# Two-block fp32 transformer on one core: attention products that end on 256 columns, folded sums of squares, one lone matmul

## The chip, the core and the metric

The kernel runs on one core of one Trainium2 chip. The metric is device time in microseconds (us): the median of several executions. The profile is one execution taken by the hardware profiler; its times count from the span's start.

## What is computed

Two transformer blocks over a sequence of 256 positions and 2048 features, all in fp32. The first has two layers: stick-breaking attention with 16 heads, then latent attention with rotary terms; each layer ends in a normalized residual update with a gated per-layer embedding. The second block has differential attention and a short convolution side by side, then a gated feed-forward of width 5632. Ten times a sum of squares over the features is needed for a root mean square norm:

```python
def rms_norm(x, g):
    xf = x.astype(jnp.float32)
    y = xf * lax.rsqrt(jnp.mean(xf * xf, axis=-1, keepdims=True) + RMS_EPS)
    return (y * g.astype(jnp.float32)).astype(x.dtype)

def residual_update(x, out, g_post, p_i, w_pp, w_pg):
    x = x + rms_norm(out, g_post)
    return x + (p_i @ w_pp) * jax.nn.sigmoid(x @ w_pg)
...
    x = x + rms_norm_2(mix, norm_mix_post[l])
    hn = rms_norm_2(x, norm_ffn_pre[l])
    f = (jax.nn.silu(hn @ w_gate[l]) * (hn @ w_up[l])) @ w_down[l]
    x = x + rms_norm_2(f, norm_ffn_post[l])
```

## The kernel before

The activations lie feature-major in SBUF: a tile is 128 features by 256 positions. Every large product is computed in three parts from operands split in two fp32r halves (high and low). SyncE loads a chunk of weights (1024 columns) into RAW, three slots; ScalarE copies its high half to WH, VectorE subtracts and writes the low half to WL, four slots each; then TensorE multiplies. A chunk of weights can be loaded into a slot of RAW only when the low half of the chunk three before it has been written. In most products one pair of matmuls does a tile: WH against both halves of the activations (512 columns), then WL against the high half (256 columns). The attention products, the transposes and the sums of squares are plain fp32 matmuls. In the trace each plain fp32 matmul is two records, each with a weight load of its own; they are called passes here.

The order of work is written by a planner, `ordered`: it emits a list of steps, and every engine walks through this list in order and does its share of each step. Dense chunks form the backbone; behind each half chunk the planner takes a step from a foreground queue (fg) or a background queue (bg). Nothing is reordered later: an engine that waits for a semaphore holds up all that stands behind it on that engine.

The names that matter here:

- A norm of the name pre0, post0, kv, ckv, cq, post1, mixpre, conv, mixpost or ffnpre gathers its squares in ACC, a tile of 128 x 2 x 256 (two halves, of even and odd feature tiles). ScalarE squares two feature tiles into SQ (step `square`, or within `next` and `conv`), and VectorE adds SQ to ACC (`addsq`, or within the same steps). The last addition has the index LASTSQ.
- The step `ones` lets TensorE multiply a matrix of ones with both halves of ACC (two matmuls of 256 columns into one PSUM region), which sums over the partitions. For mixpost the last SQ stays apart (APART) and is multiplied directly, in two further matmuls.
- The step `rstd` takes the logarithm of that sum on ScalarE (SQ<-ps in the trace), then an exponential, and VectorE improves the result in a Newton step of four short instructions. The result, RS or RSX, scales what follows.
- `a_scores` computes the transposed scores of two heads of the first attention: per head one matmul of 256 columns (keys 0 to 127) and one of 128 columns (keys 128 to 255, queries 128 to 255). `pv` multiplies the weights with the values in the same two shapes, for all three attentions.
- The feed-forward runs over eleven groups fg0 to fg10 (gate) and fu0 to fu10 (up); group 6 opens its second part.

Of the kernel before, what the change touches and what calls it, by code (L numbers as in the profile page):

```python
# [13 lines left out]
ALU = mybir.AluOpType  # L14
# [3 lines left out]
P = 128  # L18
S = 256
# [207 lines left out]
def build(nc, a, cst, onehot, gains, lams, out):  # L227
    ctx = ExitStack()
    with ctx:
# [106 lines left out]
        def tiles(t, c):  # L336
            return t[:, c:c + 2, :]

        def ordered(total):
# [368 lines left out]
            for part, (f0, f1) in enumerate(((0, 6), (6, 11))):  # L710
                for f in range(max(f0, 1), f1):
                    g = Group(f"fg{f}", wg, 512 * f, 4, K16, H, ("h3",), dst=SG, norm="ffnpre", silu=True,
                              war=(("up", f - 1),))
                    pl.dense(g)
                    pl.need(("up", f - 1, 1))
                    pl.evict(g)
                    g = Group(f"fu{f}", wu, 512 * f, 4, K16, H, ("h3",), tmp=True, norm="ffnpre",
                              war=(("up", f - 1),))
                    pl.dense(g)
                    pl.evict(g)  # L720
                    up(f, f0)
                if part == 0:
                    for m in range(4):
                        g = Group(f"dn0_{m}", wdn, 512 * m, 4, list(range(24)), ACTS, ("a", 0), natural=True,
                                  dst=T2[:, :, 512 * m:512 * m + 512])
                        pl.dense(g)
                        pl.evict(g)
                    acts_war = pl.last_chunk()
# [6 lines left out]
            for m in range(4):  # L735
# [3 lines left out]
                for b in g.banks:  # L739
# [7 lines left out]
        plan = ordered(n_chunks)  # L747
        steps, groups, chunks = plan.steps, plan.groups, plan.chunks

        LASTSQ = {"pre0": 7, "post0": 7, "kv": 7, "ckv": 1, "cq": 1, "post1": 7, "mixpre": 7, "conv": 3,  # L750
                  "mixpost": 7, "ffnpre": 7}
        NDIM = {"ckv": 512, "cq": 512, "conv": 1024}
        INRSX = ("pre0", "kv", "mixpre", "ffnpre")
        XHIGH = {"post0": O, "post1": O, "mixpost": H}

# [28 lines left out]
        def tensor_engine(e):  # L784
            pe = Waits(e)

            def mm(o, l, r, start=False):
                return e.matmul(o, l, r, start=start, stop=True, skip_group_check=True)  # L788
# [55 lines left out]
            def pv(kind, slot, vi, nb, p):  # L844
                for j in range(nb):
                    vc = (vi + j) * P
                    mm(ps[:, 6 + j, 0:S], Vn[slot][:, 0, vc:vc + P], F1[:, j, 0:S], True)
                    m = mm(ps[:, 6 + j, P:S], Vn[slot][:, 1, vc:vc + P], F1[:, j, S:384])
                m.then_inc(*ev(attended, ("pv", kind, p)))

            def turn(j):
# [4 lines left out]
            for kind, *args in steps:  # L856
# [13 lines left out]
                elif kind == "ones":  # L870
# [1 line left out]
                    i = LASTSQ[norm]  # L872
                    apart = (norm, i) in APART
                    pe.wait_ge(at(*war) if war else None, at("in", "cst"), at("acc", norm, i - apart))
                    mm(ps[:, b, 0:S], C["ones"], ACC[:, 0, :], True)
                    m = mm(ps[:, b, 0:S], C["ones"], ACC[:, 1, :])
                    if apart:

                        pe.wait_ge(at("sq", norm, i))
                        mm(ps[:, b, 0:S], C["ones"], SQ[:, 0, :])  # L880
                        m = mm(ps[:, b, 0:S], C["ones"], SQ[:, 1, :])
                    m.then_inc(*ev(summed_sq, ("ones", norm)))
                elif kind == "rcols":
                    norm, war = args
                    pe.wait_ge(at(*war) if war else None, at("rs", norm))
# [20 lines left out]
                elif kind == "a_scores":  # L906
# [2 lines left out]
                    pe.wait_ge(at(*w6), at(*w7), at("ready", f"q{p // 2}", p % 2), at("ready", f"k{p // 2}", p % 2))  # L909
                    for j in range(2):  # L910
                        q, k = qT[s][:, i0 + j, :], kT[s][:, i0 + j, :]
                        mm(ps[:, 6 + j, 0:S], k[:, 0:P], q, True)
                        m = mm(ps[:, 6 + j, S:384], k[:, P:S], q[:, P:S])
                    m.then_inc(*ev(attended, ("scores", "A", p)))
                elif kind == "a_cum":
                    p, = args
# [325 lines left out]
        def vector_engine(e):  # L1242
            dv = Waits(e)

            def tt(o, x, y, op):
                return e.tensor_tensor(o, x, y, op)  # L1246
# [17 lines left out]
            def low_of(dst, c, name, n, *events):  # L1264
# [3 lines left out]
                            dst[:, c + j, 0:S].bitcast(F32), ALU.mult, ALU.subtract)  # L1268
                m.then_inc(*ev(x_low, *events))

            def softmax_max(b0, n, scale, p, kind):
                dv.wait_ge(now(dve_att))
                e.tensor_reduce(SM[:, 0:n], ps[:, b0:b0 + n, 0:P], AX.X, ALU.max)
                e.tensor_reduce(SM[:, 2:2 + n], ps[:, b0:b0 + n, P:384], AX.X, ALU.max).then_inc(*ev(dve_att))
                dv.wait_ge(now(dve_att))
                ts(SM[:, 4:8], SM[:, 0:4], -scale, ALU.mult).then_inc(*ev(dve_att, ("negmax", kind, p)))
# [7 lines left out]
            for kind, *args in steps:  # L1284
# [49 lines left out]
                elif kind == "addsq":  # L1334
                    norm, i = args
                    dv.wait_ge(at("sq", norm, i), at("acc", norm, i - 1))
                    tt(ACC[:, :, :], ACC[:, :, :], SQ[:, :, :], ALU.add).then_inc(*ev(added, ("acc", norm, i)))
                elif kind == "rstd":
                    norm, b = args
                    rs = normed(norm)  # L1340
# [165 lines left out]
                elif kind == "next":  # L1506
# [5 lines left out]
                    low_of(H, c, name, 2, (h_, c), (h_, c + 1))  # L1512
                    if i:
                        dv.wait_ge(at("sq", name, i), at("acc", name, i - 1))
                        tt(ACC[:, :, :], ACC[:, :, :], SQ[:, :, :], ALU.add).then_inc(*ev(added, ("acc", name, i)))
                elif kind == "hb":
                    c, war = args
                    dv.wait_ge(at("xhi", "hb", c))
# [54 lines left out]
                elif kind == "conv":  # L1573
# [4 lines left out]
                    tt(c2, c2, TMPG[n_][:, :, :], ALU.mult).then_inc(*ev(added, ("cmix", m_, n_), ("conv", m_, n_)))  # L1578
                    if i:
                        dv.wait_ge(at("sq", "conv", i), at("acc", "conv", i - 1))  # L1580
                        tt(ACC[:, :, :], ACC[:, :, :], SQ[:, :, :], ALU.add).then_inc(*ev(added, ("acc", "conv", i)))
                elif kind == "cnorm":
                    c, war = args
                    tm = TMP[c // 2 % 2]
# [205 lines left out]
```

## Time and profile before

| | |
|---|---|
| median of 3 runs | 2262.48 us (2262.12 to 2266.06) |
| the profiled execution | 2257.75 us, of which its span 2256.0 us |
| TensorE (PE) busy | 2213.1 us, 98% of the span |
| weight loads (PEld) busy | 1891.6 us, 84% |
| VectorE (DVE) busy | 1378.0 us, 61% |
| ScalarE (ACT) busy | 1155.6 us, 51% |
| chain that ended last | PE 86%, DVE 6%, DMA 4%, ACT 3% |
| mean granted TensorE clock | 0.993 |

TensorE is busy nearly always, and four fifths of the chain that ended last lie on it. Where the chain leaves it, the chain passes through VectorE, ScalarE or a weight transfer, and there TensorE's own work doesn't set the time. The chain of waits is therefore read stretch by stretch, and beside it the timeline of TensorE: a wait stands in square brackets behind an instruction, with the engine that ended it.

### The profile page before, as it was taken

To read this page: it belongs to the slowest core of one execution; us is meant where nothing else is said; L and a number is where in the kernel's file an instruction comes from. 1 tells how busy PE (TensorE), PEld (TensorE's weight loads), DVE (VectorE), ACT (ScalarE), POOL (GpSimd) and SP (SyncE) were. 2 spreads that over 40 slices of the span, in tenths; PEclk is the share of its full clock that TensorE was granted. 3 is DMA by queue.
4 is the path that set the end of the run, shared out by engine and by line. 5 is a ranking of instruction groups with operands and counts; after the bars stand their busy time and mean duration, and the time that the engine had idled before them with its cause. 6 is when DMAs were issued, how large, how long until landed. Compare 5 with 4: busy or idle time off the path is not lost.

```text
span 2256.0 us, 29284 instructions
## 1 busy us (share of the span) xinstructions
PE 2213.1 (98%) x12076; PEld 1891.6 (84%) x12076; DVE 1378.0 (61%) x1731; ACT 1155.6 (51%) x1510; POOL 8.9 (0%) x20
## 2 busy tenths in 40 slices
PE   7999999999999999999999999989999999999997
PEld 6888888888888888888887888878888888888886
DVE  6555545557777565577657686577565544555644
ACT  5455454555665555566544443556444444444443
POOL 0000000000000000000000000000000000000000
PEclk9999999999999999999999999999999999999999
DMA  6555555455555444555654445545656556555654
GB/s 220 169 166 159 180 165 181 144 189 189 183 165 179 139 123 160 179 189 182 204 161 143 156 150 168 172 155 179 203 179 201 191 196 193 181 187 187 203 179 151
DMA packets 228677, 394.57 MB, mean 175 GB/s; under 512 B 24921, under 2 KB 50146, under 8 KB 228416
## 3 DMA queue, kind: packets, MB, share of 16 engines
q1 hardware_dynamic: 227312, 389.40, 53.7%
q0 software_dynamic: 800, 2.45, 0.3%
q8 instruction: 95, 1.56, 0.3%
q10 hardware_dynamic: 432, 0.85, 0.1%
q14 instruction: 38, 0.31, 0.0%
HBM read 390.55 MB, written 2.11 MB: 174 GB/s over the span
## 4 chain that ended last, share of the span: by engine, by line
PE 86%; DVE 6%; DMA 4%; ACT 3%; issue 1%; DVEq 0%; SPq 0%; ACTq 0%
PE ps L788 85%; DVE WL L1246 2%; ACT WH L1008 1%; DMA RAW<-in_w_out_b 1%; ACT T L1008 1%; PE ps L792 1%; DVE T L1246 1%; DMA RAW<-in_w_ple_gate 1%; ACT SQ L1008 1%; DMA RAW<-in_w_ple_proj 0%; DMA RAW<-in_w_out 0%; DMA XN<-in_x 0%; DMA RAW<-in_w_dkv 0%; DVE CT L1249 0%; DVE TMP L1246 0%
## 5 line engine op out<-in xcount | busy, mean ns | idle before, releaser
L1246 DVE TENSOR_TENSOR WL<-RAW,WH 128x1024 fp32r<-128x1024 f32 x734 | 890.0, 1222 | 499.3 <-ACT WH L1008 496.9
L1008 ACT ACTIVATE WH<-RAW 128x1024 fp32r<-128x1024 f32 x734 | 772.2, 1057 | 758.1 <-PE ps L788 334.1
L788 PE MATMUL ps<-H,WH 128*128 128x512 f32 x3152 | 1122.2, 400 | 9.7 <-DVE H L1249 4.8
L788 PE MATMUL ps<-H,WL 128*128 128x256 f32 x3152 | 885.9, 281 | 0.0
L788 PEld LDWEIGHTS ps<-H,WH 128*128 128x128 f32 x3152 | 594.6, 189 | 150.9 <-issue 5.2
L788 PEld LDWEIGHTS ps<-H,WL 128*128 128x128 f32 x3152 | 598.7, 190 | 0.8
L788 PE MATMUL ps<-O,WH 128*128 128x512 f32 x1344 | 478.6, 400 | 4.3 <-DVE O L1246 3.1
L788 PE MATMUL ps<-O,WL 128*128 128x256 f32 x1344 | 377.2, 281 | 0.0
L788 PEld LDWEIGHTS ps<-O,WH 128*128 128x128 f32 x1344 | 253.8, 189 | 68.2 <-issue 4.8
L788 PEld LDWEIGHTS ps<-O,WL 128*128 128x128 f32 x1344 | 255.1, 190 | 0.1
L788 PE MATMUL ps<-WH,ACTS 128*128 128x512 f32 x704 | 218.2, 390 | 0.0
L788 PEld LDWEIGHTS ps<-WH,ACTS 128*128 128x128 f32 x704 | 132.2, 188 | 27.4
L788 PE MATMUL ps<-WL,ACTS 128*128 128x512 f32 x352 | 137.1, 389 | 0.0
L788 PE MATMUL ps<-WH,H 128*128 128x512 f32 x384 | 122.0, 393 | 0.0
L788 PEld LDWEIGHTS ps<-WH,H 128*128 128x128 f32 x384 | 72.1, 188 | 15.7 <-issue 0.6
L788 PEld LDWEIGHTS ps<-WL,ACTS 128*128 128x128 f32 x352 | 66.1, 188 | 13.5
L788 PE MATMUL ps<-WL,H 128*128 128x512 f32 x192 | 74.8, 390 | 0.0
L1246 DVE TENSOR_TENSOR T<-ps,T 128x512 f32<-128x512 f32 x48 | 31.9, 689 | 58.6 <-ACT T L1008 44.0
L788 PE MATMUL ps<-CQ,WH 128*128 128x256 f32 (+1 forms) x224 | 58.3, 336 | 0.0
L1021 ACT ACTIVATE F<-ps,SM 128x128 f32<-128x128 f32 x64 | 26.0, 420 | 59.4 <-DVE SM L1253 59.4
L1246 DVE TENSOR_TENSOR ACC<-ACC,SQ 128x512 f32<-128x512 f32 x53 | 36.6, 690 | 25.1 <-ACT SQ L1008 24.9
L788 PE MATMUL ps<-CQ,WL 128*128 128x256 f32 x160 | 45.1, 282 | 0.0
(203 smaller groups left out, 1390.0 us busy)
## 6 DMA issues: line engine op xcount, KB each, us to landing
RAW<-in_w_in_a SPq DMA_DIRECT2D x128, 512.0 KB, 3.8
RAW<-in_w_in SPq DMA_DIRECT2D x96, 512.0 KB, 3.7
RAW<-in_w_gate SPq DMA_DIRECT2D x88, 512.0 KB, 4.4
RAW<-in_w_up SPq DMA_DIRECT2D x88, 512.0 KB, 4.4
RAW<-in_w_down SPq DMA_DIRECT2D x88, 512.0 KB, 4.6
RAW<-in_w_ple_gate SPq DMA_DIRECT2D x64, 512.0 KB, 4.5
RAW<-in_w_in_b SPq DMA_DIRECT2D x40, 512.0 KB, 3.6
RAW<-in_w_out_a SPq DMA_DIRECT2D x32, 512.0 KB, 4.1
```

Of the source, the lines that this page charges most:

```text
L788: return e.matmul(o, l, r, start=start, stop=True, skip_group_check=True)
L792: return e.transpose(o, i, idn)
L1008: return e.activation(o, i, f, **kw)
L1021: m = e.activation(F2[:, j, c0:c1], ps[:, b0 + j, c0:c1], ACT.Exp, bias=SM[:, 4 + cc:5 + cc], scale=scale, accum_out=SM[:, 8 + cc:9 + cc])
L1246: return e.tensor_tensor(o, x, y, op)
```

## The change

Three edits. In `a_scores` and `pv` the two matmuls of a head swap places, so that the 128-column one comes first and the 256-column one last. At nine of the ten norms VectorE adds the second half of ACC to the first right behind the last addition (a new instruction of 128 x 256, signal `folded`), and the step `ones` is one matmul in place of two; mixpost stays as it was. In the feed-forward, a single plain fp32 matmul of 256 columns (ones by the cosine table, into PSUM bank 7, read by nobody) stands after the first half chunk of group fg6.

```diff
             def pv(kind, slot, vi, nb, p):
                 for j in range(nb):
                     vc = (vi + j) * P
-                    mm(ps[:, 6 + j, 0:S], Vn[slot][:, 0, vc:vc + P], F1[:, j, 0:S], True)
-                    m = mm(ps[:, 6 + j, P:S], Vn[slot][:, 1, vc:vc + P], F1[:, j, S:384])
+                    mm(ps[:, 6 + j, P:S], Vn[slot][:, 1, vc:vc + P], F1[:, j, S:384], True)
+                    m = mm(ps[:, 6 + j, 0:S], Vn[slot][:, 0, vc:vc + P], F1[:, j, 0:S])
                 m.then_inc(*ev(attended, ("pv", kind, p)))
...
                     pe.wait_ge(at(*war) if war else None, at("in", "cst"), at("acc", norm, i - apart))
-                    mm(ps[:, b, 0:S], C["ones"], ACC[:, 0, :], True)
-                    m = mm(ps[:, b, 0:S], C["ones"], ACC[:, 1, :])
-                    if apart:
+                    if not apart:
+                        pe.wait_ge(at("folded", norm))
+                        mm(ps[:, b, 0:S], C["ones"], ACC[:, 0, :], True).then_inc(*ev(summed_sq, ("ones", norm)))
+                    else:
+                        mm(ps[:, b, 0:S], C["ones"], ACC[:, 0, :], True)
+                        mm(ps[:, b, 0:S], C["ones"], ACC[:, 1, :])
 
                         pe.wait_ge(at("sq", norm, i))
                         mm(ps[:, b, 0:S], C["ones"], SQ[:, 0, :])
-                        m = mm(ps[:, b, 0:S], C["ones"], SQ[:, 1, :])
-                    m.then_inc(*ev(summed_sq, ("ones", norm)))
+                        mm(ps[:, b, 0:S], C["ones"], SQ[:, 1, :]).then_inc(*ev(summed_sq, ("ones", norm)))
+                elif kind == "lone":
+                    pe.wait_ge(at(*args[0]))
+                    mm(ps[:, 7, 0:S], C["ones"], C["cos"], True).then_inc(*ev(summed_sq, ("lone",)))
...
+            def sum_squares(norm, i):
+
+                tt(ACC[:, :, :], ACC[:, :, :], SQ[:, :, :], ALU.add).then_inc(*ev(added, ("acc", norm, i)))
+                if i == LASTSQ[norm] and (norm, i) not in APART:
+                    dv.wait_ge(now(added))
+                    tt(ACC[:, 0, :], ACC[:, 0, :], ACC[:, 1, :], ALU.add).then_inc(*ev(added, ("folded", norm)))
+
```

On VectorE, around the last addition of the norm conv, there stands before (CT are the convolution's tiles, TMPG a scratch tile):

```order
L1246 TENSOR_TENSOR ACC<-ACC,SQ 128x512
L1246 TENSOR_TENSOR CT_68<-CT_68,TMPG_110 128x512
L1246 TENSOR_TENSOR ACC<-ACC,SQ 128x512
L1246 TENSOR_TENSOR WL<-RAW,WH 128x1024 x2
L1254 TENSOR_SCALAR SQ<-ps 128x256
L1249 SCALAR_TENSOR_TENSOR SQ<-RS 128x256
```

and now:

```order
L1253 TENSOR_TENSOR ACC<-ACC,SQ 128x512
L1253 TENSOR_TENSOR CT_68<-CT_68,TMPG_110 128x512
L1253 TENSOR_TENSOR ACC<-ACC,SQ 128x512
L1253 TENSOR_TENSOR ACC<-ACC 128x256
L1253 TENSOR_TENSOR WL<-RAW,WH 128x1024 x2
L1261 TENSOR_SCALAR SQ<-ps 128x256
L1256 SCALAR_TENSOR_TENSOR SQ<-RS 128x256
```

One short addition has come between the last sum and the two low halves of weights that stood right behind it. On TensorE, at the step `ones` of the same norm, before:

```order
L788 MATMUL ps<-O,WL 128x256
L788 MATMUL ps<-ACC,CS 128x256 x2
L788 MATMUL ps<-O,WH 128x512
L788 MATMUL ps<-O,WL 128x256
L788 MATMUL ps<-O,WH 128x512
```

and now:

```order
L790 MATMUL ps<-O,WL 128x256
L790 MATMUL ps<-ACC,CS 128x256
L790 MATMUL ps<-O,WH 128x512
L790 MATMUL ps<-O,WL 128x256
L790 MATMUL ps<-O,WH 128x512
```

The step has kept its place between the same chunks, with one matmul where two were. On TensorE, at the first product with the values (F holds the attention weights, Vn the values), before:

```order
L788 MATMUL ps<-H,WL 128x256
L788 MATMUL ps<-F_106,Vn_56 128x256
L788 MATMUL ps<-F_106,Vn_56 128x128
L788 MATMUL ps<-F_106,Vn_56 128x256
L788 MATMUL ps<-F_106,Vn_56 128x128
L788 MATMUL ps<-H,WH 128x512
```

and now:

```order
L790 MATMUL ps<-H,WL 128x256
L790 MATMUL ps<-F_106,Vn_56 128x128
L790 MATMUL ps<-F_106,Vn_56 128x256
L790 MATMUL ps<-F_106,Vn_56 128x128
L790 MATMUL ps<-F_106,Vn_56 128x256
L790 MATMUL ps<-H,WH 128x512
```

The same four matmuls stand in the same place; within each head the two have swapped.

## Rows read from the trace of the kernel before

**Rows 1.** Chain that ended last, around pre0: start us, us, what.

```profile
39.94 23.06 PE ps L788 x132
```

**Rows 2.** The same chain around mixpre.

```profile
1059.39 44.85 PE ps L788 x252
```

**Rows 3.** The same chain behind mixpost, ffnpre and group fg6 included.

```profile
1503.29 629.94 PE ps L788 x3408
```

**Rows 4.** Timeline of TensorE at pre0's sum: start us, us, engine, line, operation.

```profile
61.85 0.28 PE L788 MATMUL ps<-H,WL 128*128 128x256 f32 x1
...
63.06 0.28 PE L788 MATMUL ps<-H,WL 128*128 128x256 f32 x1
...
63.41 0.28 PE L788 MATMUL ps<-H,WL 128*128 128x256 f32 x1
```

**Rows 5.** Timeline of TensorE at a sum that is a single matmul already.

```profile
1172.76 0.28 PE L788 MATMUL ps<-H,WL 128*128 128x256 f32 x1
...
1173.54 0.28 PE L788 MATMUL ps<-H,WL 128*128 128x256 f32 x1
```

**Rows 6.** Timeline of VectorE behind the norm conv's last addition.

```profile
1403.23 0.69 DVE L1246 TENSOR_TENSOR ACC<-ACC,SQ 128x512 f32<-128x512 f32 x1 [0.70 <-ACT SQ L1008]
1403.84 2.35 DVE L1246 TENSOR_TENSOR WL<-RAW,WH 128x1024 fp32r<-128x1024 f32 x2
...
1407.09 0.42 DVE L1246 TENSOR_TENSOR SQ<-SQ 128x256 f32<-128x256 f32 x1
1407.55 0.42 DVE L1249 SCALAR_TENSOR_TENSOR RS<-SQ,RS 128x256 f32<-128x256 f32 x1
```

**Rows 7.** Timeline of TensorE at the first product with the values.

```profile
108.61 0.28 PE L788 MATMUL ps<-H,WL 128*128 128x256 f32 x1
108.73 1.47 PE L788 MATMUL ps<-F,Vn 128*128 128x256 f32 x8
...
110.27 0.28 PE L788 MATMUL ps<-H,WL 128*128 128x256 f32 x1
```

**Rows 8.** From the page: a group of weight loads, busy us, mean ns of one, idle before.

```profile
L788 PEld LDWEIGHTS ps<-H,WH 128*128 128x128 f32 x3152 | 594.6, 189 | 150.9 <-issue 5.2
```

**Rows 9.** Timeline of TensorE at post0's sum.

```profile
516.68 1.03 PE L788 MATMUL ps<-ACC,CS 128*128 128x256 f32 x4
```

**Rows 10.** Timeline of ScalarE at the same place.

```profile
516.83 1.05 ACT L1008 ACTIVATE WH<-RAW 128x1024 fp32r<-128x1024 f32 x1
517.78 0.47 ACT L1008 ACTIVATE SQ<-ps,EPS 128x256 f32<-128x256 f32 x1
```

**Rows 11.** Timeline of TensorE at kv's sum.

```profile
626.24 1.03 PE L788 MATMUL ps<-ACC,CS 128*128 128x256 f32 x4
```

**Rows 12.** Timeline of ScalarE at kv's sum.

```profile
628.68 0.47 ACT L1008 ACTIVATE SQ<-ps,EPS 128x256 f32<-128x256 f32 x1
```

**Rows 13.** Timeline of TensorE at ckv's sum.

```profile
645.20 2.08 PE L788 MATMUL ps<-ACC,CS 128*128 128x256 f32 x4 [2.17 <-DVE ACC L1246]
```

**Rows 14.** Timeline of TensorE at cq's sum.

```profile
676.85 1.10 PE L788 MATMUL ps<-ACC,CS 128*128 128x256 f32 x4
```

**Rows 15.** Timeline of TensorE at the end of that chain.

```profile
1413.98 0.77 PE L788 MATMUL ps<-O,WH 128*128 128x512 f32 x1 [3.05 <-DVE O L1246]
```

**Rows 16.** Chain that ended last behind conv's last addition.

```profile
1403.92 1.14 DVE WL L1246
...
1405.08 5.02 DMA RAW<-in_w_out
```

**Rows 17.** Busy time by stretch: us, then per engine busy (instructions); behind them PEclk, DMA share, GB/s.

```profile
645.20:648.60 3.40, 3.40 (x9) 2.85 (x10) 3.35 (x5) 3.17 (x8) 0.00 (x0) 0.50 0.34 80
...
1406.40:1409.80 3.40, 3.40 (x22) 2.97 (x21) 3.23 (x7) 0.00 (x0) 0.00 (x0) 1.00 0.87 290
...
1416.60:1420.00 3.40, 3.40 (x13) 2.92 (x12) 2.29 (x4) 0.47 (x1) 0.00 (x0) 0.50 0.74 233
...
1184.50:1187.90 3.40, 1.89 (x12) 1.40 (x11) 1.93 (x4) 2.87 (x9) 0.00 (x0) 1.00 0.00 0
```

More of the change, by code:

```diff
@@ L337, in tiles @@
             return t[:, c:c + 2, :]
+        LASTSQ = {"pre0": 7, "post0": 7, "kv": 7, "ckv": 1, "cq": 1, "post1": 7, "mixpre": 7, "conv": 3,
+                  "mixpost": 7, "ffnpre": 7}
+        NDIM = {"ckv": 512, "cq": 512, "conv": 1024}
         def ordered(total):
@@ L713, in ordered @@
                               war=(("up", f - 1),))
+                    if f == 6:
+                        pl.bg.append(task(do("lone", bank=[7], frees=[(7, ("lone",))])))
                     pl.dense(g)
@@ L748, in build @@
         steps, groups, chunks = plan.steps, plan.groups, plan.chunks
-        LASTSQ = {"pre0": 7, "post0": 7, "kv": 7, "ckv": 1, "cq": 1, "post1": 7, "mixpre": 7, "conv": 3,
-                  "mixpost": 7, "ffnpre": 7}
-        NDIM = {"ckv": 512, "cq": 512, "conv": 1024}
         INRSX = ("pre0", "kv", "mixpre", "ffnpre")
@@ L911, in tensor_engine @@
                         q, k = qT[s][:, i0 + j, :], kT[s][:, i0 + j, :]
-                        mm(ps[:, 6 + j, 0:S], k[:, 0:P], q, True)
-                        m = mm(ps[:, 6 + j, S:384], k[:, P:S], q[:, P:S])
+                        mm(ps[:, 6 + j, S:384], k[:, P:S], q[:, P:S], True)
+                        m = mm(ps[:, 6 + j, 0:S], k[:, 0:P], q)
                     m.then_inc(*ev(attended, ("scores", "A", p)))
@@ L1336, in vector_engine @@
                     dv.wait_ge(at("sq", norm, i), at("acc", norm, i - 1))
-                    tt(ACC[:, :, :], ACC[:, :, :], SQ[:, :, :], ALU.add).then_inc(*ev(added, ("acc", norm, i)))
+                    sum_squares(norm, i)
                 elif kind == "rstd":
@@ L1514, in vector_engine @@
                         dv.wait_ge(at("sq", name, i), at("acc", name, i - 1))
-                        tt(ACC[:, :, :], ACC[:, :, :], SQ[:, :, :], ALU.add).then_inc(*ev(added, ("acc", name, i)))
+                        sum_squares(name, i)
                 elif kind == "hb":
@@ L1580, in vector_engine @@
                         dv.wait_ge(at("sq", "conv", i), at("acc", "conv", i - 1))
-                        tt(ACC[:, :, :], ACC[:, :, :], SQ[:, :, :], ALU.add).then_inc(*ev(added, ("acc", "conv", i)))
+                        sum_squares("conv", i)
                 elif kind == "cnorm":
```

## Prediction

> **What bounds the kernel now.** I first read the page: TensorE is busy for 98% of the span and carries 86% of the chain that ended last, so a matmul that is taken away is worth its own length wherever that chain runs over TensorE, and nothing where it runs beside it. Nine matmuls go, one comes, and nine short instructions come on VectorE. The question at each of these places is therefore which engine the chain lies on. I read the chain of waits around each of the ten sums, then the timeline of TensorE, ScalarE or VectorE there. In the first stretch the reader sees one long piece on TensorE that holds pre0's sum [rows 1], and the same for mixpre [rows 2] and for all that stands behind mixpost up to 2133 us, ffnpre and group fg6 included [rows 3]. At the other places TensorE waits soon after the sum, or at it, for another engine.
>
> **Price of one sum's matmul.** Between two WL matmuls of neighbouring tiles there are 63.41 - 63.06 = 0.35 us in full flow. With pre0's sum between them there are 63.06 - 61.85 = 1.21 us [rows 4]. The two matmuls of the sum so cost 0.86 us, 0.43 each. The trace has a sum that is one matmul already: 1173.54 - 1172.76 = 0.78 us, less 0.35, which is again 0.43 [rows 5]. So a lone matmul of 256 columns pays no extra for being alone, and the one that is taken away and the one that is added have the same price, 0.43 us.
>
> **Price of the fold.** An instruction of 128 x 256 takes 0.42 us on VectorE, and one that waits for the one before it starts 0.04 us behind its end (1407.55 against 1407.09 + 0.42) [rows 6]. The fold is thus ready 0.46 us after the last addition has ended. What stands behind it on VectorE now starts 0.09 us before that end (1403.84 against 1403.23 + 0.69) [rows 6]; it will start 0.09 us before the end of the fold, so 0.46 us later too.
>
> **Part by part.** (1) The swap in the attention products. There are 32 such steps (eight of scores, eight of values in each of the first two attentions, eight in the third). At the first of the values the WL matmuls stand 110.27 - 108.61 = 1.66 us apart [rows 7], so its four matmuls cost 1.31 us: eight passes, four of 256 and four of 128 columns. A pass of 256 columns is 0.43 / 2 = 0.215 us [rows 5], which leaves (1.31 - 0.86) / 4 = 0.11 us for one of 128 columns, just over half. Nothing is left over for what stands behind the last, short pass, so no weight load is exposed there, and a long last pass has nothing to hide. I take 0. The bounds: a weight load could be exposed behind a short pass by at most 0.19 - 0.11 = 0.08 us (the mean duration of a load is 189 ns [rows 8]), which gives 32 x 0.08 = 2.6 us of gain; a loss is as large at most, if the load exposed were to move to the front of the group.
>
> (2) pre0, mixpre and ffnpre: the chain is on TensorE [rows 1 to 3], the last addition has ended early enough before the sum begins for the fold to fit in between, and what follows on VectorE has slack. Each gives 0.43 us: -1.29 us.
>
> (3) post0 and post1 (the same pattern twice). The sum ends at 516.68 + 1.03 = 517.71 us [rows 9], and ScalarE comes to the logarithm at 517.78 us, straight after a high half of weights that it began at 516.83 us [rows 10]. ScalarE is in a row of copies; it cannot begin earlier if the sum is ready 0.43 us earlier. From there the chain goes over VectorE to the activations for which TensorE waits 6 us later. TensorE arrives there 0.43 us earlier and waits 0.43 us longer: 0. The bounds: -0.43 us each if the chain follows after all.
>
> (4) kv. The sum ends at 626.24 + 1.03 = 627.27 us [rows 11]; ScalarE takes it up at 628.68 us [rows 12]. The chain here is one of transfers, splits and updates up to the wait of ckv. So 0, and TensorE waits the 0.43 us longer at ckv; bounds -0.43 and 0.
>
> (5) ckv, cq: TensorE waits for the last addition itself. At ckv it has waited 2.17 us for it [rows 13]; at cq it begins straight behind it [rows 14]. The fold comes into this wait with 0.46 us and one matmul goes with 0.43 us: +0.03 us each, +0.06 us. With the matmul counted at ckv's own clock (four passes in 2.08 us against 1.10 us at cq) the bound below is -0.5 us.
>
> (6) conv. Here TensorE waits for the addition too, but its own time doesn't count: 10 us later it waits 3.05 us for O [rows 15]. The chain to that wait runs from the last addition over the low half of weights that stands behind it on VectorE, the transfer that may then start into RAW (5.02 us), and on over the split to the normalized O [rows 16]. All of it stands behind the fold, and the removed matmul is off it: +0.46 us. It costs nothing if the transfer lands no later for a later issue; the bound is 0 to +0.46.
>
> (7) The lone matmul stands within a piece of the chain on TensorE [rows 3]: +0.43 us [rows 5]. Nobody reads it, and bank 7 is free there.
>
> The sum: -1.29 + 0 + 0 + 0.06 + 0.46 + 0.43 = -0.34 us. The profiled execution took 2257.75 us, so this gives 2257.4 us; it lies 4.7 us below the median of the runs shown, and against the median the same sum gives 2262.48 - 0.34 = 2262.1 us. A measurement of this kernel can tell about 0.2% from no change, which is 4.5 us.
>
> **The rivals.** A. All nine removals pay, and the folds hide: -9 x 0.43 + 0.43 = -3.4 us, 2259.0 us. For it speaks that TensorE is busy for 98% of the span; against it, that the chain leaves TensorE at six of the nine places [rows 9 to 16].
>
> B, on the other side. The clock. Behind the wait of 2.17 us at ckv TensorE runs a stretch at 0.50 of its clock (1.2 GHz in place of 2.4), and behind the wait of 3.05 us at conv a longer one, in which 13 matmuls are done in 3.4 us where 22 of the same kind are done at 1.00: (22 - 13) / 22 x 3.4 = 1.4 us lost [rows 13, 15, 17]. By (4) and (5) the wait at ckv becomes 2.17 + 0.43 + 0.46 = 3.06 us, as long as conv's is now; conv's becomes 3.05 + 0.43 = 3.5 us. If each of the two draws one more such stretch, the change costs 2 x 1.4 - 0.34 = +2.5 us, 2264.9 us; with one of them, +1.1 us. It decides from a wait somewhere between 2.17 and 3.05 us. To be slower by more than 4.5 us it takes two further stretches, such as at 1184.5 us, where TensorE stands for 1.5 us and the clock is still 1.00 [rows 17]. The Trainium skill ("TensorE: Matmul & The Clock Gate", section "HAM oscillation — how this bites in real kernels") says that a TensorE that waits for long between pieces of work takes up the next piece at the lower clock; by that rule the lengthened waits are the risk. The trace agrees at 645 us and at 1414 us.
>
> C. The swap pays as in (1): -2.6 us on top of the sum, 2259.5 us; with A, 2256.4 us. Against it stands the sum of the passes in [rows 7], to within 0.01 us. The Trainium skill (the same page, section "LDWEIGHTS (loading the stationary operand)") has a load take the number of columns over 1.2 in ns, 107 ns here by an estimate; by that figure a pass of 0.11 us covers it and this rival is worth nothing.
>
> D. The folds also delay a chain at post0, post1 and kv, where low halves of weights stand behind the addition: 3 x 0.46 = 1.4 us more, +1.0 us, 2263.5 us. Against it: the last chain runs there over ScalarE, which does not wait for VectorE at that moment.
>
> **How the numbers follow.** The forecast 0.57; A 0.13; B 0.12 (0.04 of it with two or more further stretches, about +5 us); D 0.06; C alone 0.04 and with A 0.03; one half-clock stretch fewer than before, by the same mechanism as B, 0.05. The forecast's own range is the sum with its bounds in (3) to (6): from -0.34 - 0.86 - 0.43 - 0.5 - 0.46 = -2.6 us to -0.3 us, and since the runs of one kernel spread over 4 us, some 2 us to either side. The range from 2258.5 to 2265.8 us takes in A, B with two stretches and D. Faster by over 0.2% (below 2258.0 us): C with A and part of A and of the clock's gain, 0.08. Slower by over 0.2% (above 2267.0 us): the far part of B, 0.06. Within it: 0.86.
>
> **What would show it.** In the profile after: the WL matmuls around a sum 0.78 us apart at pre0, mixpre and ffnpre, 1.66 us still at the values; ScalarE's logarithm at post0 again straight behind a copy, with TensorE's wait for O about 0.4 us longer; at ckv a wait of about 3.1 us; at conv the low half of weights 0.46 us later behind the addition, and a wait of about 3.5 us for O. Against ckv's half-clock stretch rival B is read directly. The prediction would be wrong if the chain at post0, post1 or kv turned out to wait for the sum, if the half-clock stretches changed in number, or if the tail behind a long last pass were shorter than behind a short one.

## The result, and the profile after

The changed kernel takes 2255.98 us (median of six runs, 2253.36 to 2259.17); the kernel before, run again beside it, takes 2265.06 us (six runs, 2262.12 to 2268.61). The ratio is 0.9965, with a 95% interval of 0.9953 to 0.9977: faster, by 0.35%. The forecast was 2262.1 us, no difference that can be told, and the time lies below its range (2258.5 to 2265.8 us).

The two profiled executions do not show this gain as a whole: before's took 2257.75 us, below all six of the runs just named, and after's took 2259.11 us, near the top of its own (span 2257.3 us, mean granted clock 0.995; before 0.993). So a difference of two spans says nothing here; stretches of the two traces, laid side by side, do.

The page of the profile after: busy time with shares of the span and instructions, and the chain that ended last.

```profile
PE 2207.5 (98%) x12060; PEld 1884.6 (83%) x12060; DVE 1382.3 (61%) x1740; ACT 1156.2 (51%) x1510; POOL 8.9 (0%) x20
...
PE 77%; DVE 11%; DMA 6%; ACT 4%; issue 1%; SPq 0%; DVEq 0%; ACTq 0%
```

TensorE still bounds the kernel. I went through the places of the forecast first. Timeline of TensorE after (start us, us, engine, line, operation), at pre0's sum, at the first product with the values, and at ckv's sum:

```profile
62.49 0.28 PE L790 MATMUL ps<-H,WL 128*128 128x256 f32 x1
62.61 0.59 PE L790 MATMUL ps<-ACC,CS 128*128 128x256 f32 x2
...
63.27 0.28 PE L790 MATMUL ps<-H,WL 128*128 128x256 f32 x1
...
108.67 0.28 PE L790 MATMUL ps<-H,WL 128*128 128x256 f32 x1
108.79 1.47 PE L790 MATMUL ps<-F,Vn 128*128 128x128 f32 x8
110.33 0.28 PE L790 MATMUL ps<-H,WL 128*128 128x256 f32 x1
...
644.41 0.67 PE L790 MATMUL ps<-ACC,CS 128*128 128x256 f32 x2 [3.12 <-DVE ACC L1253]
```

The WL matmuls on both sides of pre0's sum now lie 63.27 - 62.49 = 0.78 us apart, where it was 1.21 us [rows 4]: 0.43 us gone, as forecast. The values product takes 110.33 - 108.67 = 1.66 us with its short pass first, as it did with it last [rows 7]. ckv waits 3.12 us, forecast 3.06. At post0 ScalarE still goes from a copy straight to the logarithm, as in [rows 10]; timeline of ScalarE after:

```profile
514.66 1.05 ACT L1015 ACTIVATE WH<-RAW 128x1024 fp32r<-128x1024 f32 x1
515.61 0.47 ACT L1015 ACTIVATE SQ<-ps,EPS 128x256 f32<-128x256 f32 x1
```

What the forecast had left out stands between these places. Most of the kernel is a dense row of pairs, one WL matmul (256 columns) and one WH matmul (512 columns). Busy time by stretch, of the kernel before: us, then per engine busy (instructions), behind them PEclk, DMA share, GB/s.

```profile
142.00:167.00 25.00, 25.00 (x144) 21.68 (x143) 13.95 (x14) 10.43 (x12) 0.00 (x0) 1.00 0.54 171
...
1610.00:1760.00 150.00, 150.00 (x868) 132.39 (x867) 89.53 (x95) 72.85 (x82) 0.00 (x0) 1.00 0.60 188
...
1920.00:2120.00 200.00, 200.00 (x1134) 173.58 (x1133) 117.24 (x123) 94.98 (x107) 0.00 (x0) 1.00 0.58 185
```

The same stretches after:

```profile
142.00:167.00 25.00, 25.00 (x147) 21.86 (x146) 13.76 (x14) 10.87 (x12) 0.00 (x0) 1.00 0.58 174
...
1610.00:1760.00 150.00, 150.00 (x851) 130.06 (x850) 88.09 (x93) 71.51 (x81) 0.00 (x0) 1.00 0.62 186
...
1920.00:2120.00 200.00, 200.00 (x1155) 176.34 (x1154) 118.59 (x124) 96.00 (x108) 0.00 (x0) 1.00 0.64 189
```

TensorE is busy without a gap in all six rows, the granted clock is 1.00 in all six, and still the number of matmuls done in the same time differs by 2%. Behind the swapped values product (142 us) and behind the lone matmul (1920 us) more are done than before; behind ffnpre (1610 us) fewer. From the longest two: 400 / 1134 = 353 ns a pair against 400 / 1155 = 346 ns, and 300 / 868 = 346 ns against 300 / 851 = 353 ns. There are two paces, and a row of pairs has one or the other. At one pair the rows of the timeline, rounded to 0.01 us, show hardly anything (0.35 and 0.36 us between WL matmuls); only many pairs do.

In the unrounded starts I took, pair by pair, the mean distance over the six or so pairs around it: it lies at about 346.7 or 353.3 ns, 6.6 ns apart. A pair above 350 ns I call slow. A row of pairs keeps its pace until something interrupts it (plain fp32 matmuls, or a wait of TensorE), and has the same or the other behind it; in the fourteen traces of this case only three rows change their pace in their middle. In before's trace 2695 of 4565 pairs are slow. 1000 pairs are worth 6.6 us, which is close to the whole gain of 7.9 us (0.35% of 2265.06 us). **Theory P** was therefore: the change pays by the pace at which the pairs behind its edits run, and not by the matmuls that it takes away or moves.

### The profile page after: what moved, and what is told of

The parts are those of the page before. It is cut to its first block, busy times and chain, and to the rows that moved or that the text cites. A ratio compares the mean times of both kernels' runs of the same rounds, so it can differ in the third digit from the quotient of the medians.

```text
span 2257.3 us, 29264 instructions
## 1 busy us (share of the span) xinstructions
PE 2207.5 (98%) x12060; PEld 1884.6 (83%) x12060; DVE 1382.3 (61%) x1740; ACT 1156.2 (51%) x1510; POOL 8.9 (0%) x20
## 4 chain that ended last, share of the span: by engine, by line
PE 77%; DVE 11%; DMA 6%; ACT 4%; issue 1%; SPq 0%; DVEq 0%; ACTq 0%
PE ps L790 77%; DVE WL L1253 4%; DMA RAW<-in_w_ple_gate 2%; ACT WH L1015 1%; DVE TMP L1253 1%; DVE xT L1253 1%; PE ps L794 1%; DMA RAW<-in_w_out_a 1%; DMA RAW<-in_w_out 1%; ACT T L1015 1%; ACT SQ L1015 1%; DVE T L1253 1%; DMA RAW<-in_w_dkv 1%; DVE ACC L1253 0%; DVE H L1256 0%
## 5 line engine op out<-in xcount | busy, mean ns | idle before, releaser
L790 PEld LDWEIGHTS ps<-WL,ACTS 128*128 128x128 f32 x352 | 66.1, 188 | 13.7
```

## Experiments

All ratios are to the kernel before, run beside them on the same chip (medians 2264.73, 2260.21 and 2262.52 us in the three groups). The first four runs take the change apart.

**The swap alone.**

```diff
-                    mm(ps[:, 6 + j, 0:S], Vn[slot][:, 0, vc:vc + P], F1[:, j, 0:S], True)
-                    m = mm(ps[:, 6 + j, P:S], Vn[slot][:, 1, vc:vc + P], F1[:, j, S:384])
+                    mm(ps[:, 6 + j, P:S], Vn[slot][:, 1, vc:vc + P], F1[:, j, S:384], True)
+                    m = mm(ps[:, 6 + j, 0:S], Vn[slot][:, 0, vc:vc + P], F1[:, j, 0:S])
...
-                        mm(ps[:, 6 + j, 0:S], k[:, 0:P], q, True)
-                        m = mm(ps[:, 6 + j, S:384], k[:, P:S], q[:, P:S])
+                        mm(ps[:, 6 + j, S:384], k[:, P:S], q[:, P:S], True)
+                        m = mm(ps[:, 6 + j, 0:S], k[:, 0:P], q)
```

> The kernel before with the swap alone. Theory P (pace): the dense pairs of WH and WL run at one of two paces, 347 or 353 ns a pair, and the last plain fp32 pass before a dense stretch decides which one holds. Behind a product with the values that ends on 128 columns all 15 stretches of the trace before run at 353 ns, behind one that ends on 256 columns 11 of 15 of the trace after run at 347 ns. So 0.0067 us for each of some 300 to 500 pairs between 93 and 437 us: 2 to 3.5 us faster, with the pace visible in the profile. Rival F (my forecast): the swap is worth nothing, 0 within 0.5 us. Rival L (an exposed weight load behind a short pass): 2.6 us faster, but with the values' own stretch shorter than 1.66 us.

2259.42 us, 0.9978 (0.9968 to 0.9989): faster by 5.0 us. The stretch at 142 us, behind a values product:

```profile
142.00:167.00 25.00, 25.00 (x146) 21.87 (x145) 13.95 (x14) 10.91 (x12) 0.00 (x0) 1.00 0.57 174
240.00:265.00 25.00, 25.00 (x146) 21.86 (x145) 13.95 (x14) 10.91 (x12) 0.00 (x0) 1.00 0.57 177
```

146 matmuls where before has 144. The step that the forecast set at 0 is worth 5.0 us (2.5 to 7.2 us) by itself. The clock does not explain it: averaged over the runs the granted clock was 0.9951 with the swap and 0.9949 in the kernel before beside it, and 0.0002 x 2260 = 0.5 us.

**The folds alone** (`sum_squares` and the single matmul in `ones`, no swap, no lone matmul).

```diff
-                    mm(ps[:, b, 0:S], C["ones"], ACC[:, 0, :], True)
-                    m = mm(ps[:, b, 0:S], C["ones"], ACC[:, 1, :])
+                    if not apart:
+                        pe.wait_ge(at("folded", norm))
+                        mm(ps[:, b, 0:S], C["ones"], ACC[:, 0, :], True).then_inc(*ev(summed_sq, ("ones", norm)))
...
+                if i == LASTSQ[norm] and (norm, i) not in APART:
+                    dv.wait_ge(now(added))
+                    tt(ACC[:, 0, :], ACC[:, 0, :], ACC[:, 1, :], ALU.add).then_inc(*ev(added, ("folded", norm)))
```

> The kernel before with the folded sums alone. Forecast F: -1.29 us at pre0, mixpre, ffnpre, +0.06 at ckv and cq, +0.46 at conv, so -0.8 us. Theory P: the same, plus whatever pace the sums leave behind; the long stretch behind ffnpre (671 pairs up to 1773 us) is worth 4.5 us, so -0.8 us with 4.5 us to either side. Rival A (all removals pay): -3.9 us with the pace unchanged.

2262.15 us, 0.9994 (0.9984 to 1.0004): no difference that can be told, as the forecast's steps (2) to (6) add up to (-0.77 us). Its stretch behind ffnpre is slow, as after's is:

```profile
1610.00:1760.00 150.00, 150.00 (x851) 130.13 (x851) 87.88 (x92) 70.64 (x79) 0.00 (x0) 1.00 0.62 189
```

**The lone matmul alone.**

```diff
+                    if f == 6:
+                        pl.bg.append(task(do("lone", f, bank=[7], frees=[(7, ("lone", f))])))
...
+                elif kind == "lone":
+                    pe.wait_ge(at(*args[1]))
+                    mm(ps[:, 7, 0:S], C["ones"], C["cos"], True).then_inc(*ev(summed_sq, ("lone", args[0])))
```

> The kernel before with the lone matmul in group fg6 alone. Forecast F: +0.43 us. Theory P: it switches the 640 pairs behind it (1904 to 2130 us) from 353 to 347 ns, -4.2 + 0.43 = -3.8 us, and the profile shows 347 ns there.

2258.86 us, 0.9978 (0.9969 to 0.9987): one matmul whose result nobody reads makes the kernel 5.0 us faster. Behind it:

```profile
1920.00:2120.00 200.00, 200.00 (x1156) 176.34 (x1155) 118.33 (x124) 95.61 (x108) 0.00 (x0) 1.00 0.63 188
```

The row of pairs goes on to 2130 us at this pace, some 640 pairs: 640 x 6.6 ns = 4.2 us, less the 0.43 us of the matmul itself, gives 3.8 us, inside the interval (2.9 to 7.0 us). (The mean granted clock, 0.9953 against 0.9949, could give 0.9 us at most.) But the same trace is slow behind ffnpre, where before's is fast:

```profile
1610.00:1760.00 150.00, 150.00 (x851) 130.06 (x850) 87.61 (x92) 71.74 (x81) 0.00 (x0) 1.00 0.62 185
```

Up to 1904 us the two kernels hold the same instructions, so the pace there differs from one execution to the next. Over the whole trace this run has 2695 - 2487 = 208 slow pairs fewer than before's, 1.4 us: the 3.8 us are read from the one stretch, not from the count.

**The changed kernel again**, beside them.

> The changed kernel once more, on the chip of the other three. Its time less that of the kernel before should be the sum of the three parts if they are independent: by F -0.3 us, by P about -8 us. Its profile shows whether the stretch behind ffnpre (1558 to 1778 us) runs at 353 ns in every execution, as in the first profile, or changes from one execution to the next.

2256.09 us, 0.9963 (0.9949 to 0.9976). The stretch behind a values product, fast in the first trace of this kernel, is slow in this one:

```profile
142.00:167.00 25.00, 25.00 (x143) 21.73 (x142) 13.90 (x14) 10.53 (x11) 0.00 (x0) 1.00 0.56 172
```

So a product that ends on 256 columns makes the fast pace frequent there and not certain. The three parts alone add up to -0.22 - 0.06 - 0.22 = -0.50%, together they give -0.37%; the intervals allow both.

The next four ask whether it is the interruption or its form that counts, and whether more is to be had. **A lone matmul of 128 columns** in the same place:

```diff
+                    mm(ps[:, 7, 0:P], C["ones"], C["cos"][:, 0:P], True).then_inc(*ev(summed_sq, ("lone", args[0])))
```

> The kernel before with a lone matmul in group fg6, of 128 columns in place of 256. If the columns of the last plain pass decide the pace (a product with the values that ends on 128 columns left 353 ns behind it in all 45 stretches of three traces), the 640 pairs behind it stay at 353 ns and the change costs 0.2 us. If any interruption will do, they run at 347 ns and it gains 4 us, as with 256 columns.

2262.70 us, 1.0007 (0.9998 to 1.0016). Behind it:

```profile
1920.00:2120.00 200.00, 200.00 (x1134) 173.53 (x1133) 116.90 (x123) 94.23 (x106) 0.00 (x0) 1.00 0.60 183
```

**Two matmuls of 256 columns** there:

```diff
+                    mm(ps[:, 7, 0:S], C["ones"], C["cos"], True)
+                    mm(ps[:, 7, 0:S], C["ones"], C["sin"]).then_inc(*ev(summed_sq, ("lone", args[0])))
```

> The kernel before with two matmuls of 256 columns into one region in group fg6, as a sum had before the change. If the last pass decides: 347 ns behind it, -4.2 + 0.86 = -3.4 us. If the number of passes decides too (behind sums of four passes the pace was 347 ns in about half of the cases, behind sums of two in most): 353 ns, +0.9 us.

2257.25 us, 0.9983 (0.9974 to 0.9992). Behind them:

```profile
1920.00:2120.00 200.00, 200.00 (x1157) 176.34 (x1156) 119.06 (x124) 96.75 (x109) 0.00 (x0) 1.00 0.62 188
```

So the interruption alone does nothing: with 128 columns the pairs behind stay slow and the kernel takes as long as before, with one or two matmuls of 256 columns they run fast and it gains (two of 256 against one of 128: 2257.25 - 2262.70 = -5.5 us). The place is the same, the work around it too. In the fourteen traces of this case the stretch from 1920 to 2120 us holds 1155 to 1157 matmuls in the ten with a plain matmul of 256 columns (one or two) in fg6, and 1133 to 1135 in the four without. At this place, then, the form of what stands in front sets the pace behind. One thing no run tells apart: in all ten the few pairs in front of it were slow (353.3 ns), so 256 columns may set the fast pace or may only change the pace that was there.

**The changed kernel with a second lone matmul in fg2** (`if f in (2, 6)`), to mend the slow stretch behind ffnpre:

```diff
-                    if f == 6:
+                    if f in (2, 6):
```

> The changed kernel with a second lone matmul, in group fg2. The stretch from 1558 to 1778 us (623 pairs) ran at 353 ns in both profiles of the changed kernel. If the lone matmul sets the pace anew, the part of it behind fg2, some 450 pairs, goes to 347 ns: 450 x 0.0067 = 3.0 us less 0.43, 2.6 us faster than the changed kernel, about 0.9951 of the kernel before. By the forecast's view: 0.43 us slower than the changed kernel.

2252.62 us, 0.9967 (0.9955 to 0.9979). By theory P about 0.9951 was expected; this is the ratio of the changed kernel, which did not run beside it. The stretch is fast again:

```profile
1610.00:1760.00 150.00, 150.00 (x867) 131.18 (x866) 89.88 (x94) 72.64 (x82) 0.00 (x0) 1.00 0.63 190
```

**Two more of them**, early in each of the output projections of the first two attention layers (at 441 and 913 us):

```diff
+                pl.bg.append(task(do("lone", norm, bank=[7], frees=[(7, ("lone", norm))])))
```

> The same with two more lone matmuls, in the output products of the first and the second attention layer (slow stretches of 158 pairs from 464 us and of some 240 pairs from 893 us in three of four traces). Theory P: up to 0.0067 x 300 - 0.86 = 1.1 us more than with two. Rival: TensorE waits a little later for another engine there (post0, post1), and the gain goes into that wait, so 0.86 us slower or no change.

2251.66 us, 0.9963 (0.9950 to 0.9976). The pairs behind all four lone matmuls are fast, but the ratio is that of the changed kernel: a second miss. The last group of runs put these side by side, first **the changed kernel a third time**:

> The changed kernel, as the reference of this group: about 0.9963 of the kernel before. If the fold delays VectorE there, TensorE again pauses for a low half of weights near 1556 us and the 623 pairs behind run at 353 ns.

2255.86 us, 0.9966 (0.9954 to 0.9979). Behind ffnpre it is slow once more:

```profile
1610.00:1760.00 150.00, 150.00 (x851) 129.99 (x851) 88.75 (x93) 71.70 (x81) 0.00 (x0) 1.00 0.61 185
```

**The second lone matmul in fg2**, again:

> The changed kernel with a second lone matmul, in group fg2, beside the changed kernel on one chip: 506 pairs behind it at 347 ns in place of 353, 3.4 us less 0.43: 2.9 us faster than the changed kernel (0.9950 of the kernel before). By the forecast: 0.43 us slower than it.

2255.41 us, 0.9969 (0.9957 to 0.9981). A miss again, where 2.9 us less than the changed kernel were expected: the profile shows the stretch fast,

```profile
1610.00:1760.00 150.00, 150.00 (x867) 131.16 (x867) 89.62 (x94) 73.00 (x83) 0.00 (x0) 1.00 0.62 188
```

and yet the median is the changed kernel's within 0.5 us. **The changed kernel without the fold at ffnpre** (its sum is two matmuls again):

```diff
+                    if norm == "ffnpre":
+                        mm(ps[:, b, 0:S], C["ones"], ACC[:, 0, :], True)
+                        mm(ps[:, b, 0:S], C["ones"], ACC[:, 1, :]).then_inc(*ev(summed_sq, ("ones", norm)))
+                    elif not apart:
...
-                if i == LASTSQ[norm] and (norm, i) not in APART:
+                if i == LASTSQ[norm] and (norm, i) not in APART and norm != "ffnpre":
```

> The changed kernel with the sum of ffnpre as before (two matmuls, no fold). Theory P with the pause: without the fold's 0.46 us on VectorE there is no pause near 1556 us, 670 pairs run at 347 ns, -4.1 + 0.43 = -3.7 us against the changed kernel. The forecast gave the fold 0.43 us of gain there: 0.43 us slower.

2254.37 us, 0.9963 (0.9950 to 0.9976): 1.5 us below the changed kernel where 3.7 us were expected, of the right sign but not to be told from it. In its trace no wait comes at 1558 us, and the stretch behind is fast:

```profile
1610.00:1760.00 150.00, 150.00 (x868) 132.25 (x867) 89.98 (x94) 72.58 (x83) 0.00 (x0) 1.00 0.64 189
```

**The swap and two lone matmuls (fg2, fg6), and no fold at all**:

```diff
+                    if f in (2, 6):
+                        pl.bg.append(task(do("lone", f, bank=[7], frees=[(7, ("lone", f))])))
...
-                    mm(ps[:, 6 + j, 0:S], Vn[slot][:, 0, vc:vc + P], F1[:, j, 0:S], True)
-                    m = mm(ps[:, 6 + j, P:S], Vn[slot][:, 1, vc:vc + P], F1[:, j, S:384])
+                    mm(ps[:, 6 + j, P:S], Vn[slot][:, 1, vc:vc + P], F1[:, j, S:384], True)
+                    m = mm(ps[:, 6 + j, 0:S], Vn[slot][:, 0, vc:vc + P], F1[:, j, 0:S])
```

> The kernel before with the swap and the lone matmuls in fg2 and fg6, no folds anywhere. The folds were worth 1.3 us within 2.3 us when alone; so this is slower than the changed kernel with two lone matmuls by the sum of pre0 and mixpre, about 1 us, or equal: 0.9950 to 0.9960 of the kernel before. By the forecast: +0.9 us against the kernel before.

2255.36 us, 0.9970 (0.9959 to 0.9981): the changed kernel's gain without any of its nine folds, though with one lone matmul more. No version here is measurably faster than the changed kernel.

**The traces taken together.** Slow pairs of some 4560, counted as above, and the time of the same execution:

| kernel | slow pairs | us | ratio of the runs |
|---|---|---|---|
| before | 2695 | 2257.75 | 1 |
| changed (three traces) | 2556, 2363, 1980 | 2259.11, 2256.83, 2256.26 | 0.9965, 0.9963, 0.9966 |
| swap alone | 2151 | 2258.57 | 0.9978 |
| folds alone | 3486 | 2264.82 | 0.9994 |
| lone alone | 2487 | 2258.86 | 0.9978 |
| lone of 128 | 2712 | 2262.85 | 1.0007 |
| two of 256 | 2396 | 2255.07 | 0.9983 |
| changed + fg2 (two traces) | 1886, 1617 | 2252.99, 2257.41 | 0.9967, 0.9969 |
| changed + three more | 1907 | 2257.67 | 0.9963 |
| changed, ffnpre unfolded | 1591 | 2254.56 | 0.9963 |
| swap, two lones, no fold | 2205 | 2258.54 | 0.9970 |

Over the fourteen executions the time goes with the count (correlation 0.77), at 4.7 ns for a slow pair by the fitted line; with 6.6 ns taken off for each slow pair the fourteen times lie within 2239.3 to 2246.7 us, where they had spread from 2253.0 to 2264.8. The correlation leans on one trace: without that of the folds alone it is 0.60. The rest, some 7 us, is something that the count does not hold. A part of it is waiting: TensorE's waits, summed over a trace, come to 28.3 us in before's, the least of the fourteen, to 36.3 us in after's, and to 39.0 us at most (correlation with the rest: 0.61). That is why the two profiled executions hide the gain. Less of it is the clock: apart from the last 12 us or so, TensorE ran at 0.50 of its clock for 20.5 us in before's trace, for 13.7 us in after's and for 6.8 to 17.1 us in the others (correlation with the time: 0.18).

What stands in front of a row of pairs, and what pace it then has (rows counted are those long enough to tell; the two first attentions): behind a values product that ends on 128 columns, all 75 of 75 are slow (15 in each trace of before, folds alone, lone alone, lone of 128, two of 256). Behind the same product ending on 256 columns, fast are 11, 10 and 12 of 15 in the changed kernel's traces, 11 of 15 with the swap alone, 12, 12 and 13 of 15 in the changed kernel with a lone matmul in fg2 (two traces) and with ffnpre unfolded, but only 8 of 15 in the two left, with three more lone matmuls and with no fold at all. Behind scores that end on 128 columns 7 of 8 are slow in before; ending on 256, 6 of 8 are fast in the profiled execution of after, all 8 with the swap alone, 5 of 8 in the two just named. Behind lone matmuls of 256 columns (one or two) 16 of 16 rows are fast, all with slow pairs in front. The rule is not whole, though: in the third attention the values product ends on 256 columns in the changed kernel too, and 6 of the 7 rows behind it stay slow; and behind the norms' sums, which all end on 256 columns, 39 of the 56 rows long enough to tell are fast.

## Why the prediction was wrong

**Step (1), the swap, "I take 0": this step failed.** It costed the product by its own length, and that was right: 1.66 us before and after. It did not ask how fast the pairs behind it run. Alone the swap is worth -5.0 us. **Rival C** had a size near it (-2.6 us) but by a weight load left uncovered at the end of the product; since the length there did not change, its mechanism fell. The Trainium skill ("TensorE: Matmul & The Clock Gate", section "LDWEIGHTS (loading the stationary operand)") makes a load 107 ns long by an estimate; the trace has a mean of 189 ns [rows 8], and the measurement decides. Rivals A and C together gave 2256.4 us, within half a microsecond of the result; that is luck, since neither mechanism is there.

**Step (7), the lone matmul, "+0.43 us": this step failed too.** The 0.43 us is there; timeline of TensorE after:

```profile
1910.59 0.28 PE L790 MATMUL ps<-H,WL 128*128 128x256 f32 x1
1910.70 0.59 PE L790 MATMUL ps<-CS 128*128 128x256 f32 x2
1910.95 0.58 PE L790 MATMUL ps<-H,WH 128*128 128x512 f32 x1
1911.37 0.28 PE L790 MATMUL ps<-H,WL 128*128 128x256 f32 x1
...
1912.41 0.28 PE L790 MATMUL ps<-H,WL 128*128 128x256 f32 x1
```

1911.37 - 1910.59 = 0.78 us, less 0.35. But the 640 pairs behind go 6.6 ns faster each, and alone it is worth -5.0 us. By the medians these two steps carry the miss: I had taken a matmul whose result nobody reads for pure cost because the only thing I priced was its own time. The rows to see it by were there: in before's trace the 1610 us stretch does 868 matmuls in 150 us and the 1920 us stretch 1134 in 200 us, the same work at two speeds with the clock at 1.00 and TensorE never idle.

**Step (2), pre0, mixpre, ffnpre at -0.43 us each: at ffnpre this step failed.** The price held at pre0 and mixpre (0.78 us between the WL matmuls where there were 1.21). At ffnpre the forecast had the fold fit in before the sum begins, and gave what follows on VectorE slack; neither holds. Timeline of TensorE at ffnpre's sum, before and then after:

```profile
1539.64 0.28 PE L788 MATMUL ps<-H,WL 128*128 128x256 f32 x1
...
1540.86 0.28 PE L788 MATMUL ps<-H,WL 128*128 128x256 f32 x1
```

```profile
1540.17 0.28 PE L790 MATMUL ps<-H,WL 128*128 128x256 f32 x1
1540.44 0.67 PE L790 MATMUL ps<-ACC,CS 128*128 128x256 f32 x2
...
1541.35 0.28 PE L790 MATMUL ps<-H,WL 128*128 128x256 f32 x1
```

The WL matmuls lie 1541.35 - 1540.17 = 1.18 us apart where there were 1540.86 - 1539.64 = 1.22 us: 0.04 us gained and not 0.43. The fold ends at 1539.87 + 0.42 = 1540.29 us (below), which is when the sum would begin in full flow (0.12 us behind the WL matmul, as at pre0); it begins 0.15 us later. In the three other traces with this fold that have no second lone matmul the distance is 1.15 to 1.30 us. Where the pairs in front are fast, TensorE comes there earlier, and the distance is 1.68 to 1.71 us with the fold (three traces) and 1.64 and 1.69 us without it (two). So the -1.29 us of this step measured -0.90 us.

Behind it VectorE has too little slack as well. Before, TensorE did not wait for the low half of weights that VectorE started at 1555.58 us, 17.20 us behind the start of ffnpre's last addition; after, that start is 1556.83 - 1539.14 = 17.69 us behind it. Timeline of VectorE and of TensorE after:

```profile
1539.14 0.69 DVE L1253 TENSOR_TENSOR ACC<-ACC,SQ 128x512 f32<-128x512 f32 x1 [0.70 <-ACT SQ L1015]
1539.87 0.42 DVE L1253 TENSOR_TENSOR ACC<-ACC 128x256 f32<-128x256 f32 x1
...
1556.83 1.22 DVE L1253 TENSOR_TENSOR WL<-RAW,WH 128x1024 fp32r<-128x1024 f32 x1
```

```profile
1557.65 0.28 PE L790 MATMUL ps<-H,WL 128*128 128x256 f32 x1
1558.10 0.50 PE L790 MATMUL ps<-H,WH 128*128 128x512 f32 x1 [0.17 <-DVE WL L1253]
1558.44 0.28 PE L790 MATMUL ps<-H,WL 128*128 128x256 f32 x1
```

VectorE comes 0.49 us later behind the addition, TensorE waits 0.17 us for a low half, and from there the pairs are slow: 623 of them, 623 x 6.6 ns = 4.1 us, behind a wait of 0.17 us. The folds alone show the same wait 0.18 us long (at 1560 us) and the same 851 matmuls; without the fold at ffnpre the wait and the slow stretch are both gone. Slow pairs come on the way from ffnpre's sum to fg2 in all seven traces with this fold and in two of the seven without it, so the fold makes them likely; but the wait is not their only cause. With the lone matmul alone they begin at 1576.6 us without a fold; with three more lone matmuls and in the first trace with one more they begin at the sum itself, with no such wait behind it, and so they do in the kernel without any fold. And what the traces say should be worth 4 us was, in the medians, -1.5 us at best.

**Steps (3) and (4), post0, post1 and kv at 0,** were not separated. ScalarE's rows at post0 are as forecast. The wait for O there, forecast 0.4 us longer, grew by 0.05 us (from a WL matmul to the O matmul behind it 0.39 us against 0.34); TensorE instead waits 0.36 us for RS. At kv it now waits 0.54 us for ACC (0.29 and 0.81 us in the changed kernel's other traces), which it did not before, nor does with the folds alone. The folds alone make -1.3 us (-3.6 to +0.9). **Rival A** would give -9 x 0.43 = -3.9 us there, just outside the interval, and it gives the wrong place: the kernel without a fold has the same gain. **Rival D** would give -0.77 + 1.4 = +0.6 us, which the interval doesn't exclude; it stays open.

**Step (5), ckv +0.03 us:** the wait is 3.12 us, forecast 3.06. At cq TensorE now waits 0.65 us for the fold, where it began straight behind the addition.

**Step (6), conv +0.46 us.** The fold stands where it should, and the low halves start 0.07 us before its end (timeline of VectorE after):

```profile
1404.78 0.42 DVE L1253 TENSOR_TENSOR ACC<-ACC 128x256 f32<-128x256 f32 x1
1405.13 2.35 DVE L1253 TENSOR_TENSOR WL<-RAW,WH 128x1024 fp32r<-128x1024 f32 x2
```

The chain behind it and its end are these (chain that ended last: start us, us, what; timeline of TensorE, both of after):

```profile
1405.21 1.15 DVE WL L1253
...
1406.37 4.32 DMA RAW<-in_w_out
```

```profile
1414.58 0.47 PE L790 MATMUL ps<-O,WH 128*128 128x512 f32 x1 [2.36 <-DVE O L1253]
```

The chain is the one named, but its transfer took 4.32 us where it had taken 5.02 [rows 16], and the wait came to 2.36 us, forecast 3.5. The size is not confirmed: the transfer's own variation is larger than it.

**Rival B, more stretches at half clock, fell.** ckv still has one, conv none in this execution (compare [rows 17]); busy time by stretch, after:

```profile
645.40:648.80 3.40, 3.40 (x13) 2.81 (x12) 3.22 (x8) 2.25 (x6) 0.00 (x0) 0.50 0.57 158
1413.20:1416.60 3.40, 2.02 (x11) 1.82 (x12) 3.40 (x7) 2.49 (x4) 0.00 (x0) 1.00 0.62 201
```

So there were fewer of them, not more, in the profiled execution (the changed kernel's third trace has one at 1400 us); a lengthened wait at ckv (2.17 to 3.12 us) drew no further one. In the runs behind the medians the mean granted clock of the changed kernel was 0.9962 and 0.9949 where that of the kernel before was 0.9949 and 0.9948, worth 2.9 us at most in one group (0.0013 x 2260) and 0.2 us in the other, with nearly the same ratio in both; so the clock is not the cause of the gain.

**The size.** The counted pairs do not make up the whole gain. Before has 2695 slow pairs, the changed kernel 2300 on average of its three traces; 395 x 6.6 ns = 2.6 us. The forecast's own -0.34 us is used up by the 0.39 us that did not come at ffnpre, so 2.6 us stand against 7.9 us measured (5.2 to 10.6). The pace of executions without a profile isn't recorded, and the one trace of before is one of its shortest executions, with the least waiting of all traces, so its count may be lower than is usual; this stays an explanation that no run has tested. **The range** missed it because its lower end came from rival A and the runs' spread; no term in it allowed an edit to act on the pairs behind it. Its other part was thin as well: before's median moved between 2260.2 and 2265.1 us from one set of runs to the next.

**What stays open.** What in the chip makes the two paces and passes one on; why the 256-column rule holds mostly behind the first two attentions' products and not behind the third's; whether 256 columns set the fast pace at fg6 or only change the one in front; and why a lone matmul in fg2, which makes the pairs from 1600 to 1778 us fast in both of its traces (178 / 0.347 = some 510 pairs, 3.4 us), did not show in the medians, while the one in fg6 did. That the lone matmul pays by the pace behind it is shown by its form at one place; for the swap the pace is seen in the stretches and no run separates it from other effects; that the pace explains all of the gain is not shown.

## What to carry over

Where one engine is busy without a gap and bounds the kernel, count its instructions per microsecond in each long stretch of the same work before costing an edit: equal work at unequal speed, at an equal clock, is time that no view of waits shows. Cost an interruption of a dense row not by its own length but by what the hundreds of instructions behind it do, and try its form (here 128 or 256 columns last) as well as its place. Check for every norm by itself that an added instruction ends before the one that waits for it. And read such a gain from alternated runs and from stretches, since a single pair of profiled executions had its sign wrong here.

## What the runs showed of the hardware that I had not expected

- A dense row of pairs of fp32r matmuls (256 and 512 columns) ran at one of two paces, about 346.7 and 353.3 ns a pair, with the granted clock at 1.00 in both; 868 against 851 matmuls in 150 us.
- The pace lasted over 600 pairs and more, until plain fp32 matmuls or a wait came in between. At fg6 plain fp32 matmuls of 256 columns left fast pairs behind them in all ten traces that had them, and one alone gave 0.22% (0.13 to 0.31%); one of 128 columns left slow ones and gave nothing.
- A wait of 0.17 us was followed by a change of it, at 1558 us, and in the changed kernel's second trace a gap longer by only 0.05 us than in full flow (0.17 us between two matmuls in place of 0.12 us, at 1555.7 us) was too. The same gap at 1557.8 us with the lone matmul alone left fast pairs fast.
